# Hybrid decoder block on eight cores: a new end for the last two tiles, and a reordered gating loop on VectorE

## The diff under test

Two parts. In the gating stage `dve_sp` is cut in two: it only takes the spatial product out of PSUM, and the new `dve_b` does the multiplication into the gate; inside a group of four heads VectorE now takes out head m+1 before it multiplies head m (across groups, too, for the last two groups). In the last stage the final norms of tiles 14 and 15 leave `act_sqb`, `pool_rsb` and `dve_fin`: ScalarE squares (tile 15 in two halves) and takes the square root itself, behind a small Sqrt issued after `act_PT(15)` and before `act_sqb(13)`; VectorE multiplies by the norm's weights before the root is there and takes the reciprocal; ScalarE scales all of tile 14 and the first half of tile 15, VectorE the second half; the halves of tile 15 are stored from two queues. VectorE does `dve_fin(13)` now ahead of `dve_add2(14, 1)`, where it was behind it.

```diff
@@ -247,6 +247,10 @@
         den = ar.alloc([2, 4], F32)
         rden = ar.alloc([2, 4], F32)
 
+        end = ar.alloc([12], F32)
+        xg14 = x1T[:, :, :, :].rearrange("p a k t -> p (a k t)").bitcast(F32)
+        xg15 = x1b[:, :, :].rearrange("p a n -> p (a n)").bitcast(F32)
+
         def xst(i):
 
             return mixT[:, STAGE[i % NXS if i < 16 else i - 14], :].bitcast(F32)
@@ -311,6 +315,10 @@
 
         s_dx, s_dp = [sem("dx0"), sem("dx1")], [sem("dp0"), sem("dp1")]
         s_xa2, s_sqb, s_tmb, s_rsb, s_fin = sem("xa2"), sem("sqb"), sem("tmb"), sem("rsb"), sem("fin")
+
+        s_q14, s_d14, s_r14, s_g14, s_f14 = sem("q14"), sem("d14"), sem("r14"), sem("g14"), sem("f14")
+        s_q15, s_t15, s_d15, s_r15, s_g15 = sem("q15"), sem("t15"), sem("d15"), sem("r15"), sem("g15")
+        s_f15a, s_f15b, s_table = sem("f15a"), sem("f15b"), sem("table")
 
         def back_of(i):
 
@@ -790,6 +798,34 @@
             e.activation(out=PT[:, t % 2, :, :].rearrange("p c t -> p (c t)"), in_=psT[5][:, :],
                          func=AF.Copy).then_inc(s_pt, 1)
 
+        def act_end(e):
+            xl, xm = 14 % NX1, 15 % NX1
+            e.wait_ge(s_xa2, 30)
+            e.wait_ge(s_sqb, 14)
+            e.activation(out=sq2, in_=x1[:, xl, :], func=AF.Square, accum_out=end[:, 0:1]).then_inc(s_q14, 1)
+            e.wait_ge(s_q14, 1)
+            e.activation(out=end[:, 1:2], in_=end[:, 0:1], func=AF.Sqrt, scale=1.0 / D, bias=epsb[:, :]).then_inc(s_d14, 1)
+
+            e.wait_ge(s_xa2, 31)
+            e.activation(out=sq2[:, 0:512], in_=x1[:, xm, 0:512], func=AF.Square, accum_out=end[:, 3:4]).then_inc(s_q15, 1)
+            e.wait_ge(s_r14, 1)
+            e.wait_ge(s_g14, 1)
+            e.activation(out=x1[:, xl, :], in_=xg14, func=AF.Copy, scale=end[:, 2:3]).then_inc(s_f14, 1)
+            e.wait_ge(s_q15, 1)
+            e.activation(out=end[:, 4:5], in_=end[:, 3:4], func=AF.Identity, scale=1.0 / D,
+                         bias=epsb[:, :]).then_inc(s_t15, 1)
+            e.wait_ge(s_xa2, 32)
+            e.activation(out=sq2[:, 512:1024], in_=x1[:, xm, 512:1024], func=AF.Square,
+                         accum_out=end[:, 5:6]).then_inc(s_q15, 1)
+            e.wait_ge(s_q15, 2)
+            e.wait_ge(s_t15, 1)
+            e.activation(out=end[:, 6:7], in_=end[:, 5:6], func=AF.Sqrt, scale=1.0 / D, bias=end[:, 4:5]).then_inc(s_d15, 1)
+            e.wait_ge(s_r15, 1)
+            e.wait_ge(s_g15, 1)
+            e.activation(out=x1[:, xm, 0:512], in_=xg15[:, 0:512], func=AF.Copy, scale=end[:, 7:8]).then_inc(s_f15a, 1)
+            e.wait_ge(s_f15a, 1)
+            e.dma_start(out=out_d[15 * 128:16 * 128, 0:512], in_=x1[:, xm, 0:512]).then_inc(s_st[xm], 16)
+
         def act_attention(e):
             for n in range(NT - 1):
                 if n >= 3:
@@ -803,9 +839,10 @@
             act_PT(e, 14)
             act_exp(e, 15)
             act_PT(e, 15)
+
+            e.activation(out=end[:, 8:9], in_=epsb[:, :], func=AF.Sqrt).then_inc(s_table, 1)
             act_sqb(e, 13)
-            act_sqb(e, 14)
-            act_sqb(e, 15)
+            act_end(e)
 
         def act_prog(e):
             e.wait_ge(s_const, 4)
@@ -1013,8 +1050,8 @@
             ins.then_inc(s_of[kind], 1)
 
         def dve_sp(e, m):
+
             j, tg = head(m)
-            mix = mixT[:, 8 + j, tg * 512:(tg + 1) * 512]
             e.wait_ge(s_sp, m + 1)
             if m >= 2:
                 e.wait_ge(s_b, m - 1)
@@ -1022,6 +1059,10 @@
                                    in0=psf[SPB[m % 3]][:, :].rearrange("p (c t) -> p c t", c=4), scalar=lng[:, j:j + 1],
                                    in1=Rb[:, j, :].unsqueeze(1).broadcast_to([128, 4, 128]),
                                    op0=ALU.mult, op1=ALU.add).then_inc(s_spt, 1)
+
+        def dve_b(e, m):
+            j, tg = head(m)
+            mix = mixT[:, 8 + j, tg * 512:(tg + 1) * 512]
             e.wait_ge(s_spt, m + 1)
             e.wait_ge(s_bu, m + 1)
             e.tensor_tensor(out=mix, in0=mix, in1=spt[:, m % 2, :], op=ALU.mult).then_inc(s_b, 1)
@@ -1090,6 +1131,35 @@
             e.wait_ge(s_rsb, t + 1)
             e.scalar_tensor_tensor(out=x1[:, t % NX1, :], in0=x1[:, t % NX1, :], scalar=rsb[:, t % NS2:t % NS2 + 1],
                                    in1=gfin, op0=ALU.mult, op1=ALU.mult).then_inc(s_fin, 1)
+
+        def dve_gain15(e, cg):
+
+            lo, hi = cg * 512, (cg + 1) * 512
+            if cg == 0:
+                e.wait_ge(s_dx[0], 16 * 8)
+                e.wait_ge(s_nT, 1)
+            e.wait_ge(s_xa2, 31 + cg)
+            e.tensor_tensor(out=xg15[:, lo:hi], in0=x1[:, 15 % NX1, lo:hi], in1=gfin[:, lo:hi],
+                            op=ALU.mult).then_inc(s_g15, 1)
+
+        def dve_end(e):
+            e.wait_ge(s_xa2, 30)
+            e.wait_ge(s_sc, 32)
+            e.tensor_tensor(out=xg14, in0=x1[:, 14 % NX1, :], in1=gfin, op=ALU.mult).then_inc(s_g14, 1)
+            dve_add2(e, 15, 0)
+            e.wait_ge(s_d14, 1)
+            e.reciprocal(out=end[:, 2:3], in_=end[:, 1:2]).then_inc(s_r14, 1)
+            dve_gain15(e, 0)
+            dve_add2(e, 15, 1)
+            dve_gain15(e, 1)
+            e.wait_ge(s_d15, 1)
+            e.reciprocal(out=end[:, 7:8], in_=end[:, 6:7]).then_inc(s_r15, 1)
+            e.wait_ge(s_r15, 1)
+            e.wait_ge(s_g15, 2)
+
+            e.wait_ge(s_q15, 2)
+            e.tensor_scalar(out=x1[:, 15 % NX1, 512:1024], in0=xg15[:, 512:1024], scalar1=end[:, 7:8], scalar2=None,
+                            op0=ALU.mult).then_inc(s_f15b, 1)
 
         def dve_attention(e):
             for n in range(NT - 1):
@@ -1122,12 +1192,9 @@
             dve_add2(e, 13, 1)
             dve_fin(e, 12)
             dve_add2(e, 14, 0)
+            dve_fin(e, 13)
             dve_add2(e, 14, 1)
-            dve_fin(e, 13)
-            dve_add2(e, 15, 0)
-            dve_add2(e, 15, 1)
-            dve_fin(e, 14)
-            dve_fin(e, 15)
+            dve_end(e)
 
         def dve_prog(e):
             e.wait_ge(s_ident, 16)
@@ -1216,12 +1283,20 @@
                     dve_fold(e, FOLD[ringno(j, tg)])
             for tt in range(4):
                 dve_stats(e, 1, tt)
-            for i in range(8):
-                for hh in range(4):
-                    dve_sp(e, 4 * i + hh)
-                if i < 6:
-                    for tt in range(4):
-                        dve_stats(e, i + 2, tt)
+
+            for i in range(6):
+                dve_sp(e, 4 * i)
+                for hh in range(3):
+                    dve_sp(e, 4 * i + hh + 1)
+                    dve_b(e, 4 * i + hh)
+                dve_b(e, 4 * i + 3)
+                for tt in range(4):
+                    dve_stats(e, i + 2, tt)
+            dve_sp(e, 24)
+            for m in range(24, 31):
+                dve_sp(e, m + 1)
+                dve_b(e, m)
+            dve_b(e, 31)
             dve_attention(e)
 
 
@@ -1380,7 +1455,7 @@
                     pool_rsb(e, n - 3)
                 pool_rsa(e, n)
             pool_rsa(e, 15)
-            for t in range(12, NT):
+            for t in (12, 13):
                 pool_rsb(e, t)
 
 
@@ -1454,10 +1529,14 @@
                     sp_xT(e, n)
                 if 3 <= n < NT - 1:
                     sp_x1(e, n + 1)
-            for t in range(NT - 3, NT):
-                sp_store(e, t)
+            sp_store(e, 13)
+            e.wait_ge(s_f14, 1)
+            e.dma_start(out=out_d[14 * 128:15 * 128, :], in_=x1[:, 14 % NX1, :]).then_inc(s_st[14 % NX1], 16)
+            e.wait_ge(s_f15b, 1)
+            e.dma_start(out=out_d[15 * 128:16 * 128, 512:1024], in_=x1[:, 15 % NX1, 512:1024]).then_inc(s_st[15 % NX1], 16)
             for xl in range(NX1):
-                e.wait_ge(s_st[xl], 16 * (NT // NX1))
+
+                e.wait_ge(s_st[xl], 16 * (NT // NX1 + (xl == 15 % NX1)))
 
         with nc.Block() as block:
             @block.tensor
```

## What the kernel has to compute

```python
def mixer_sublayer(h, w_in, conv_w, gm_ln_g, gm_ln_b, gm_ws, gm_bs, w_out):
    proj = h @ w_in
    gb, gc, xa, za, u, v, zb = jnp.split(proj, ...)      # 7 x 1024 columns
    a = gb * causal_depthwise_conv(gc * xa, conv_w)
    a = a * jax.nn.silu(za)
    # sp = tril(W_s[h]) @ LayerNorm(v) + b_s[h], inside chunks of 128; result u * sp
    bo = chunked_spatial_gating(jax.nn.gelu(u), jax.nn.gelu(v),
                                gm_ln_g, gm_ln_b, gm_ws, gm_bs)
    bo = bo * jax.nn.silu(zb)
    return jnp.concatenate([a, bo], axis=-1) @ w_out

def reference(x, mem, ...):
    h = rms_norm(x, norm_mix_g)
    x = x + mixer_sublayer(h, ...)
    h = rms_norm(x, norm_x_g); m = rms_norm(mem, norm_mem_g)
    x = x + memory_cross_attention(h, m, w_q, w_kv, w_xo)   # 4 heads, 256 memory rows
    return rms_norm(x, norm_final_g)                        # x * g / sqrt(mean(x*x) + 1e-6)
```

## The kernel as it stood

| what | before |
|---|---|
| median of 3 runs | 690.97 us |
| the profiled execution's own time | 691.03 us |
| its span on the slowest core (core 3) | 688.5 us |
| spans of the eight cores | 686.4 to 688.5 us |
| granted TensorE clock of the cores, share of full speed | 0.996 to 0.997 |
| TensorE busy | 661.4 us, 96% |
| VectorE / ScalarE / GpSimd busy | 378.3 / 284.6 / 176.5 us |

### Profiler output for the unedited kernel

How to read it: one execution, slowest core, us unless ns; L and a number is a source line. 1 busy time by engine, 2 the same in 40 slices (tenths; PEclk the granted TensorE clock), 3 DMA queues, 4 the chain that set the end, 5 groups by cost and what they waited for, 6 DMA issues and landing times.

```text
span 688.0 us, 11599 instructions; the slowest of 8 cores (686.4 to 688.5 us)
## 1 busy us (share of the span) xinstructions
PE 661.4 (96%) x3587; PEld 326.4 (47%) x3654; DVE 378.3 (55%) x840; ACT 284.6 (41%) x603; POOL 176.5 (26%) x266
## 2 busy tenths in 40 slices
PE   4899999999999999999999999999999999999995
PEld 2656444475444444554444444444444444444442
DVE  4574688531645636333457676564555555555555
ACT  5563343242322223222577777743343234323442
POOL 1000265220313213010356566650101010110101
PEclk9999999999999999999999999999999999999998
DMA  7991258950095930419092040064253445344503
GB/s 187 234 275 25 38 75 127 150 95 2 2 143 83 142 62 2 75 16 154 1 142 43 4 76 1 0 155 107 63 137 92 111 119 136 94 107 123 136 18 122
DMA packets 56957, 63.27 MB, mean 92 GB/s; under 512 B 33601, under 2 KB 39873, under 8 KB 56898
## 3 DMA queue, kind: packets, MB, share of 16 engines
q0 software_dynamic: 17632, 27.56, 26.7%
q1 hardware_dynamic: 39266, 34.98, 18.2%
HBM read 74.10 MB, written 8.39 MB: 120 GB/s over the span
## 4 chain that ended last, share of the span: by engine, by line
PE 92%; DMA 3%; DVE 2%; issue 2%; POOL 1%; ACT 0%; SPq 0%; POOLq 0%; DVEq 0%; ACTq 0%
PE ps L372 44%; PE ps L486 16%; PE ps L458 8%; PE ps L530 8%; PE ps L509 8%; DMA sb_mixT<-x 3%; PE ps L423 2%; PE ps L389 1%; PE ps L437 1%; PE ps L445 1%; PE ps L472 1%; PE ps L353 1%; DVE sb_regB L925 1%; PE ps L409 0%; DVE sb_regB L1021 0%
## 5 line engine op out<-in xcount | busy, mean ns | idle before, releaser
L372 PE MATMUL ps<-sb_regA,sb_regB 128*128 128x512 bf16 x1440 | 328.5, 378 | 2.3 <-issue 0.2
L372 PEld LDWEIGHTS ps<-sb_regA,sb_regB 128*128 128x128 bf16 x1480 | 140.9, 97 | 160.6
L715 ACT ACTIVATE sb_regB<-ps 128x512 bf16<-128x512 f32 x112 | 66.7, 596 | 119.3 <-PE ps L372 96.4
L486 PE MATMUL ps<-sb_wout,sb_mixT 128*128 128x512 bf16 x503 | 112.5, 379 | 0.5
L486 PEld LDWEIGHTS ps<-sb_wout,sb_mixT 128*128 128x128 bf16 x512 | 50.0, 98 | 59.9
L715 ACT ACTIVATE sb_mixT<-ps 128x512 bf16<-128x512 f32 x64 | 38.2, 597 | 86.1 <-PE ps L372 86.1
L1256 POOL TENSOR_TENSOR sb_mixT<-sb_mixT,sb_regB 128x512 bf16<-128x512 bf16 x32 | 37.0, 1156 | 142.4 <-DVE sb_regB L997 130.6
L990 DVE SCALAR_TENSOR_TENSOR sb_regB<-sb_regB,sb_convw 128x512 bf16<-128x512 bf16 x56 | 57.9, 1034 | 5.8
L509 PE MATMUL ps<-sb_regB,sb_regA 128*128 128x512 bf16 x250 | 57.5, 379 | 0.3
L530 PE MATMUL ps<-sb_regB 128*128 128x512 bf16 x250 | 57.4, 379 | 0.3
L968 DVE TENSOR_TENSOR sb_regB<-ps,sb_regB 128x512 bf16<-128x512 f32 x28 | 19.3, 690 | 69.5 <-PE ps L372 69.4
(11 more groups left out here) (107 smaller groups left out, 622.5 us busy)
## 6 DMA issues: line engine op xcount, KB each, us to landing
sb_regB<-w_in POOLq DMA_DIRECT2D x48, 256.0 KB, 7.2
sb_mixT<-x SPq DMA_DIRECT2D x16, 512.0 KB, 7.1
sb_regA<-x SPq DMA_DIRECT2D x16, 512.0 KB, 4.1
out<-sb_regA SPq DMA_DIRECT2D x16, 512.0 KB, 2.6
sb_wout<-w_kv POOLq DMA_DIRECT2D x4, 1024.0 KB, 12.5
sb_wout<-w_out POOLq DMA_DIRECT2D x4, 1024.0 KB, 11.7
sb_wout<-w_qt POOLq DMA_DIRECT2D x1, 2048.0 KB, 19.9
sb_wout<-w_xo POOLq DMA_DIRECT2D x1, 2048.0 KB, 20.2
```

What stands on the lines that cost most here:

```text
L372: ins = e.matmul(out=ps[:, :], lhsT=wblk[:, slot, k, :], rhs=hT[:, k, 2 + tg * 512:2 + (tg + 1) * 512], start=(k == 0), stop=(k == 7))
L486: ins = e.matmul(out=psf[S1B[cg]][:, :], lhsT=mixT[:, jc, t * 128:(t + 1) * 128], rhs=wout[:, jc, cg * 512:(cg + 1) * 512], start=(n == 0) ...
L715: e.activation(out=out, in_=psf[n % 3][:, 0:width], func=func).then_inc(s_of[g[0]], 1)
```

## On the chip

Change in run time: +0.21%.

The changed kernel takes 692.02 us (median of 20 runs, 690.93 us the fastest) against 690.63 us for the kernel before in the same session. The ratio is 1.0021 with a 95% interval of 1.0014 to 1.0028: slower by about 1.4 us (0.9 to 1.9). The profiled span of the slowest core is 690.2 us against 688.5 us.

What follows compares the result with a forecast made beforehand. TensorE was taken to set the time. Gating -1.0 us and the end (-1.3 + 1.7 + 0.7, about +1.1, half stores -0.3) summed to about -0.2 us, 690.8 us; predicted 690.6 us, range 688.8 to 692.8.

Steps and rivals of the forecast that it cites:

- the gating half: Gating stage: taking the next head out first should remove TensorE's one wait of 0.97 us, about -1.0 us.
- the end: Last tiles: -1.3 + 1.7 + 0.7, about +1.1 us, of which half stores may give 0.3 back.
- this mechanism: Last tiles: the early Sqrt's table load delays tile 13's norm and the addition behind it; TensorE ends about 1.7 us later.
- The shorter last chain: From the last addition's start to the norm's end: 4.5 us becomes about 3.2 if both engines are free, -1.3 us.
- The weight products ahead of the last addition: VectorE's weight products of tiles 14 and 15, among which the last addition waits another 0.7 us or so.
- Half stores on two queues: Final stores of tile 15: storing in halves may give 0.3 us back.
- Two more table loads for Identity: Last chain: Identity on ScalarE under the Sqrt table forces two more loads, 2.6 us, for about 693.4 us.

## Afterwards

### Why the prediction was wrong

The prediction summed about -1.0 us from the gating half and about +0.8 us at the end, which gives 690.8 us; it then named 690.6 us, a shade faster, without a reason for the last 0.2 us. The kernel became slower by 1.4 us: the -1.0 us did not come at all, and the end cost 1.4 us where 0.8 had been forecast.

In what follows a head is one of the 32 pieces of the gating stage, a take-out is VectorE's reading of a head's spatial product out of PSUM, and the norm of a tile of 128 tokens is a square on ScalarE, a root, and a multiplication by the root on VectorE.

**The main cause of the loss.** The new Sqrt ahead of tile 13's square makes ScalarE load a table there: 1.28 us, and 0.20 us for the Sqrt. Tile 13's root and norm come 1.5 us later than with the Sqrt behind the square; VectorE, which runs in order and now has this norm ahead of the addition of tile 14's second half, adds late, and TensorE's last product waits 1.74 us for that addition. With this one Sqrt moved behind the square the kernel took 690.62 us, ratio 1.0002 (0.9993 to 1.0011) to the kernel before: the loss is gone, and all else of the change was still in. The prediction had this mechanism and its size (1.7 us) right; it expected other terms to make up for it.

The Trainium skill, "ScalarE: Activation LUTs", section "What ACT_TABLE_LOAD costs", gives about 1283 ns for the load and as much again, about 1380 ns, for a drain at every switch. The trace agrees with the first (1283 ns) and shows nothing of the second here: the load starts at 675.34 us, 0.02 us after the copy ahead of it ends (674.30 + 1.02), and tile 13's square starts 1.40 us after the load's start.

**Step that failed: the gating half, -1.0 us, measured 0.** The prediction read in the trace that TensorE's one wait in the gating stage, 0.97 us up to 453.27 us, was ended by a take-out on VectorE, and concluded that an earlier take-out removes it. But the product that waits is that of head 28; in the program it needs the take-out of head 25, which frees its PSUM bank, and a piece of the normalised input, which ScalarE writes. The take-outs of the kernel before, from VectorE's timeline, are those of heads 25, 26 and 27:

```profile
449.67 0.74 DVE L1021 SCALAR_TENSOR_TENSOR sb_regB<-ps,sb_lng,sb_regB 128x512 bf16<-128x512 f32 x1
...
450.96 0.74 DVE L1021 SCALAR_TENSOR_TENSOR sb_regB<-ps,sb_lng,sb_regB 128x512 bf16<-128x512 f32 x1
...
452.50 0.74 DVE L1021 SCALAR_TENSOR_TENSOR sb_regB<-ps,sb_lng,sb_regB 128x512 bf16<-128x512 f32 x1
```

Head 25's ended at 450.41 us, 1.9 us before TensorE ran out of work at 452.30. Head 27's ended at 453.24 us, just ahead of TensorE's start at 453.27, and the profile named it, by coincidence. What did end the wait is in ScalarE's timeline of the same kernel (the GELU of head 26, the GELU of head 28, and two pieces):

```profile
448.78 0.60 ACT L715 ACTIVATE sb_regB<-ps 128x512 bf16<-128x512 f32 x1 [1.99 <-POOL sb_mixT L1281]
...
452.05 0.58 ACT L715 ACTIVATE sb_regB<-ps 128x512 bf16<-128x512 f32 x1
452.53 0.87 ACT L753 ACTIVATE sb_kT<-sb_kT,sb_regB 128x128 bf16<-128x128 bf16 x2
```

Each of the two pieces takes about 0.48 us, so the first one ended at about 453.0 us, 0.26 us ahead of TensorE's start. ScalarE came to it late: it had stood for 1.99 us ahead of head 26's GELU, waiting for GpSimd. In the changed kernel VectorE did take out earlier, heads 24 and 25 by 445.17 us and head 27 by 452.57, and TensorE still waited 0.98 us, until 453.94:

```profile
443.79 1.38 DVE L1058 SCALAR_TENSOR_TENSOR sb_regB<-ps,sb_lng,sb_regB 128x512 bf16<-128x512 f32 x2
...
451.82 0.75 DVE L1058 SCALAR_TENSOR_TENSOR sb_regB<-ps,sb_lng,sb_regB 128x512 bf16<-128x512 f32 x1
```

With VectorE's loop as before and only ScalarE's pieces moved up the kernel took 689.17 us, 0.9981 (0.9970 to 0.9991) of the time before, and the wait was gone. With the old gating loop put back into the changed kernel, the new end alone, it took 692.04 us against the changed kernel's 692.02, with the same waits of 1.0 and 1.7 us: the new loop moved nothing.

**The shorter last chain: -1.3 us forecast, -1.0 measured.** This term covers the time from the start of the last addition to the end of tile 15's norm: 4.53 us before, 3.52 us after (683.68 to 687.20), where 3.2 had been forecast if both engines were free. ScalarE was not: it was scaling tile 14 (683.69, 1.13 us) and doing a small Identity (0.28 us) when the last half could be squared, so the square starts 1.24 us after the addition's start, where it was 0.90 us before. These 0.34 us are the shortfall.

**The weight products ahead of the last addition: +0.7 forecast, +0.7 measured.** VectorE's products of tiles 14 and 15 with the norm's weights now stand among the last additions. Counted from the start of the addition of tile 14's first half, which both kernels have, the last addition starts 7.65 us later in the changed kernel and 5.18 us later in the one before. Of the difference of 2.47 us 1.74 is TensorE's wait, and 0.73 the rest. The rest is what is left over, not measured by itself; but with the Sqrt moved the last addition starts 0.96 us later than in the kernel before, and less TensorE's wait there, 0.23 us, it is 0.73 again. The last chain is 1.0 us shorter in that kernel too, so the two cancel, which is why the end with the Sqrt moved gains next to nothing (12.62 us from that event to the end of the span, against 12.79 before).

**Half stores on two queues: -0.3 forecast, -0.1 measured.** No row stood behind the forecast of 0.3. From the end of the last scaling to the end of the span it was 3.08 us and is 3.00, a difference within the 0.1 us to which the spans are known. The two halves of 256 KB land 2.0 and 2.6 us after issue in the changed kernel; the last two whole stores of 512 KB in the kernel before took 2.6 us (median).

**TensorE's wait as the whole loss** would have been the wrong reading, too: with the addition put back ahead of tile 13's norm TensorE did not wait for it, and the kernel still took 691.60 us, 1.0015 (1.0007 to 1.0024) of the time before, since the late norm held VectorE's queue until the last additions: by the trace the end was 0.66 us longer than before, half of the loss.

**Two more table loads for Identity**, which the prediction named as the strongest way to a slower end (693.4 us), did not come: only one load stands in the last 20 us, and Identity ran in 0.28 us after a Sqrt, with no load between. The Trainium skill, "ScalarE: Activation LUTs", section "Table sets: the hidden batching unit", says that cheap functions such as identity are in every set; the trace agrees with that.

The sum with measured terms: 2.47 us for the later addition, -1.01 for the shorter chain, -0.08 for the store, 0.0 from the gating stage: +1.38 us, where the clock says +1.4.

### What to carry to other kernels

Check a profile's releaser against the program: write down which count of which semaphore the waiting instruction needs, find the instruction that reached it, and see if it ended just ahead of the wait's end. An early table load belongs where its engine would idle, not merely early: here moving it by one instruction was worth 1.4 us, because the work that it delayed stood at the head of another engine's in-order queue. And a wait on the busiest engine can be only the visible part: with TensorE's wait removed, the in-order queue that had caused it kept half of the loss.

### What the runs showed of the hardware that was not expected

The profile can put a wait down to an engine that had no part in it: for the same wait of 1.0 us it named VectorE in two kernels (the one before and the one with only the new end) and ScalarE in the three others that had the wait, and of the changes tried only a reordering of ScalarE's work removed it. Two stores of half the size from two queues ended hardly sooner than one whole store from one queue: 3.00 against 3.08 us from the last scaling to the end of the span.
